# Wide products of 512 columns for the input's high and low part in three linear maps of a two-block kernel

## The chip, the cores and the metric

The kernel runs on one core of a Trainium2 chip. The metric is the device time of one execution in microseconds (us); less is better.

## The reference

The program computes two transformer-like blocks over 256 tokens of width 1024, in fp32. The first block has a hybrid mixer, an attention mixer and two layers of expert selection. The change touches only the second block, which has two layers. What matters of it is

```python
h = h + mixed @ w_out[i]
h = h + memory_cross_attention(rmsnorm_2(h, ln_x[i]), rmsnorm_2(mem, ln_mem[i]),
                               x_wq[i], x_wk[i], x_wv[i], x_wo[i], x_qnorm[i], x_knorm[i])
hn = rmsnorm_2(h, ln_mlp[i])
h = h + jnp.square(jax.nn.relu(hn @ mlp_w1[i])) @ mlp_w2[i]
```

`w_out` and `x_wo` are 1024 x 1024 (the mixer output and, at the end of the cross attention, its output), `mlp_w1` is 1024 x 4096 and `mlp_w2` is 4096 x 1024 (the perceptron).

## The kernel before, in words

Activations lie feature-major: 128 partitions, chunks of 128 features, 256 tokens (T) in the free dimension. TensorE multiplies in the type fp32r, which keeps fewer bits than fp32. So each operand is split into a high part (the value copied as fp32r) and a low part (what is left), and a product is three: high weights by high input, high weights by low input, low weights by high input. `split_steps` (L339) does this for one weight chunk `k` in lines 359, 360 and 361, each a matmul of 128x128 weights by 256 columns.

**Weights and pieces.** SyncE loads weights into a ring of three slots of 4096 columns. A slot is worked off in two pieces of 2048 columns. For each piece ScalarE (ACT) copies the high part to one of two places (`split_high`, L412 to L422), and VectorE (DVE) subtracts and writes the low part over the slot (`split_low`, L424 to L430). `split_high` of piece p waits until TensorE has finished piece p-2. A piece is 16 steps `k`, 48 products. The mixer output has 4 pieces, the cross attention output 4, `mlp1` and `mlp2` 16 each: 40 pieces per layer.

**PSUM.** There are two pools of four banks of 512 columns, "act" and "dve". A bank holds two output chunks side by side. `acquire` (L227) waits until the bank's last reader has counted; `take` waits for TensorE's count.

**Order of the work.** Each engine runs its own program in order, written out by hand. In the perceptron, `mlp_act` runs a loop over p from 2 to 33: `split_high` of piece p, then for the pair i = p-2 a Relu out of PSUM (L2796), a Square (L2801) and the copy to the high part of the activation (L2803). `mlp_dve` runs `split_low` of piece p, then the low part of the activation (L2817), and in the second half `residual_bank` (L568), which adds one bank (two chunks, 512 columns) to the residual `x` (L570). In the mixer output, `mixers_dve` does `split_low` for the last two pieces of the mixer output, then the norm of the memory (eight operations at L2653), the signal `mem_ready` that lets SyncE load the weights of `x_k` (`x_wk`) over the memory's slot, the split of the normed memory (L443), and only then the four `residual_bank`. Behind the third and the fourth of them stands a `split_low` of a piece of `x_k`. In the cross attention output, `cross_dve` alternates `split_low` and `residual_bank`; its four `split_low` are for the last two pieces of the cross attention output and the first two of `mlp1`. `x_complete` (L575) signals that `x` is whole; `block_norm_act` squares it by pairs (L528).

Of the kernel before, what the change touches and what calls it, by code (L numbers as in the profile page):

```python
# [13 lines left out]
F32 = mybir.dt.float32  # L14
# [3 lines left out]
ALU = mybir.AluOpType  # L18
# [3 lines left out]
P = 128  # L22
# [116 lines left out]
def two_blocks(nc, a, upto=99):  # L139
    ctx = ExitStack()  # L140
    with ctx:
# [21 lines left out]
        uvr, uvr_r = two_views("uvr", UV_RING * UV_W)  # L163
        xt, xt_r = two_views("xt", DC * T)
        ht, ht_r = two_views("ht", DC * T)
# [211 lines left out]

        def split_tm_steps(name, x_high, x_low, ncols, pool, reader):
# [188 lines left out]

        def residual_bank(b):  # L568

            VE.tensor_tensor(x[:, 2 * b:2 * b + 2, :], take("dve").rearrange("p (c n) -> p c n", c=2),  # L570
                x[:, 2 * b:2 * b + 2, :], ALU.add).then_inc(S["residual_in"], 1)
            VE.wait_ge(S["residual_in"], S.nth(VE, "residual_in"))
# [1436 lines left out]
        def second_places():  # L2009
# [60 lines left out]
            z.mix_high, z.mix_low = split_at_(base + 3072, 2048), split_at_(base + 5120, 2048)  # L2070
            z.mn_high, z.mn_low = split_at_(SCR_N - 2048, 2048), split_at_(after_norm[0], 2048)
# [7 lines left out]
            back(after_norm)  # L2079
            z.act_high, z.act_low = parts(r.split(D_FF // P * T)), parts(r.split(D_FF // P * T))  # L2080
            z.h_high = parts(uvr_r[:, 4096:4096 + DC * T])
            z.relu = [parts(uvr[:, 6144 + i * 512:6144 + (i + 1) * 512]) for i in range(2)]
# [134 lines left out]
        def mixers_pe(L):  # L2217
# [151 lines left out]
            split_linear("mix_out", z.mix_high, z.mix_low, DC, D, "dve", "residual_in", first="mix_split")  # L2369
# [306 lines left out]
        def cross_pe(L):  # L2676
# [30 lines left out]
            split_linear("x_o", z.h_high, h_low, DC, D, "dve", "residual_in", first="x_split")  # L2707
# [71 lines left out]
        NF = D_FF // P // 2  # L2779

        def mlp_pe(L):
            z = z2
            block_norm_pe(z.sq)
            split_linear("mlp1", z.h_high, h_low, DC, D_FF, "act", "relu_out", first="x_split")
            split_linear("mlp2", z.act_high, z.act_low, D_FF // P, D, "dve", "residual_in", first="act_split")

        def mlp_act(L):
# [3 lines left out]
            for p in range(2, 2 * NF + 2):  # L2791
                if p < 2 * NF:
                    split_high()
                if p - 2 < NF:
                    i = p - 2
# [3 lines left out]
                    if i >= 2:  # L2799
                        SE.wait_ge(S["act_split"], NF * L + i - 1)  # L2800
# [196 lines left out]
```

## Time and profile before

| | |
|---|---|
| device time, median of 3 runs | 3819.13 us (3817.52 to 3819.42) |
| the profiled execution: its own time | 3818.29 us |
| its span in the trace | 3816.5 us |
| TensorE (PE) busy | 3504.1 us, 92% |
| VectorE (DVE) busy | 2053.6 us, 54% |
| ScalarE (ACT) busy | 1758.1 us, 46% |
| mean granted TensorE clock | 0.949 of full |
| read from HBM | 560.89 MB |

The profiled execution takes 1.8 us more than its span, and 0.8 us less than the median. In a timeline row the first number is the start in us from the span's start, the second the duration in us from the first start to the last end of the merged instructions (xN is how many), then engine, line, operation, output and inputs, and in brackets the idle time before it and what ended it. In a group row the numbers behind the bar are the busy time in us and the mean of one instruction in ns. PE is the matmul, PEld the load of its weights. Busy times of matmuls overlap, so the pace is read from starts, not from durations.

### The profile page before, as it was taken

What the parts mean: (1) busy time and instruction counts of PE and PEld (TensorE: products, weight loads), DVE (VectorE), ACT (ScalarE), POOL (GpSimd) and SP (SyncE); (2) the same over time, 40 slices, a digit from 0 to 9 for tenths busy, and PEclk for the clock granted to TensorE, in tenths of its full rate; (3) what the DMA queues carried; (4) which work ended last, traced back from release to release, by engine and by line L of the source; (5) the groups of instructions that cost most, each with busy time, mean ns of one, the idle gap of its engine ahead of it and who ended that gap; (6) DMA issues with size and microseconds to landing.
All of it is one profiled execution on the core that took longest, in us unless ns stands there. A gap on an engine that the chain in (4) does not pass through costs nothing.

```text
span 3816.5 us, 55423 instructions
## 1 busy us (share of the span) xinstructions
PE 3504.1 (92%) x23038; PEld 3155.4 (83%) x23038; DVE 2053.6 (54%) x3172; ACT 1758.1 (46%) x2666; POOL 639.1 (17%) x260
## 2 busy tenths in 40 slices
PE   5898999999999899999999989988979999889799
PEld 5756999998887669999988867778869877788699
DVE  6523675647775135846555555655444456554443
ACT  3512456654444223566645543434546344344462
POOL 0000586650000004966600000000000000000000
PEclk7988999999999889999999998989999989899999
DMA  6133454457886314544465552223425522234245
GB/s 229 67 133 111 139 182 146 142 166 260 275 277 197 121 45 138 180 152 140 149 199 193 193 177 94 95 86 122 166 88 174 152 94 92 88 122 155 89 160 139
DMA packets 264701, 565.54 MB, mean 148 GB/s; under 512 B 15038, under 2 KB 91138, under 8 KB 263682
## 3 DMA queue, kind: packets, MB, share of 16 engines
q1 hardware_dynamic: 264452, 561.99, 44.3%
q8 instruction: 184, 3.01, 0.3%
q14 instruction: 65, 0.53, 0.0%
HBM read 560.89 MB, written 1.05 MB: 147 GB/s over the span
## 4 chain that ended last, share of the span: by engine, by line
PE 82%; DVE 7%; ACT 4%; DMA 2%; issue 2%; POOL 2%; SPq 0%; DVEq 0%; ACTq 0%
PE ps L359 8%; PE ps L361 8%; PE ps L360 8%; PE ps L1674 6%; PE ps L1594 6%; PE ps L1676 6%; PE ps L1675 6%; PE ps L1595 6%; PE ps L1596 6%; PE ps L286 5%; PE ps L1641 3%; POOL uvr_split L1970 2%; PE ps L741 1%; PE ps L487 1%; DVE ring_split L430 1%
## 5 line engine op out<-in xcount | busy, mean ns | idle before, releaser
L1970 POOL TENSOR_TENSOR uvr_split<-uvr,high_split 128x1024 fp32r<-128x1024 f32 x172 | 437.9, 2549 | 1192.1 <-ACT high_split L1717 1192.1
L1596 PE MATMUL ps<-consts_sb_split,uvr_split 128*128 128x256 f32 x2048 | 579.1, 283 | 0.0
L361 PE MATMUL ps<-uvr_split,ring_split 128*128 128x256 f32 (+1 forms) x1840 | 527.6, 287 | 0.0
L1717 ACT ACTIVATE high_split<-uvr 128x1024 fp32r<-128x1024 f32 x342 | 360.9, 1056 | 244.1 <-PE ps L1676 193.5
L1594 PE MATMUL ps<-consts_sb_split,high_split 128*128 128x256 f32 x1376 | 397.8, 289 | 3.2 <-ACT big L473 1.8
L1675 PE MATMUL ps<-uvr_split,hot_split 128*128 128x512 f32 x1024 | 398.9, 390 | 0.0
L1596 PEld LDWEIGHTS ps<-consts_sb_split,uvr_split 128*128 128x128 f32 x2048 | 392.0, 191 | 0.0
L473 ACT ACTIVATE big<-ps 128x512 f32<-128x512 f32 (+1 forms) x226 | 132.4, 586 | 559.7 <-PE ps L361 227.9
L1595 PE MATMUL ps<-ht_split,high_split 128*128 128x256 f32 x1376 | 389.0, 283 | 0.0
L430 DVE TENSOR_TENSOR ring_split<-big,high_split 128x2048 fp32r<-128x2048 f32 (+1 forms) x97 | 217.6, 2243 | 276.3 <-ACT high_split L422 275.6
L430 DVE TENSOR_TENSOR ring_split<-big,hot_split 128x2048 fp32r<-128x2048 f32 (+1 forms) x96 | 217.4, 2264 | 276.5 <-ACT hot_split L422 276.0
L361 PEld LDWEIGHTS ps<-uvr_split,ring_split 128*128 128x128 f32 (+1 forms) x1840 | 359.8, 196 | 0.0
L359 PE MATMUL ps<-uvr_split,high_split 128*128 128x256 f32 (+1 forms) x920 | 267.3, 291 | 24.7 <-DVE ht_split L443 20.0
L359 PE MATMUL ps<-uvr_split,hot_split 128*128 128x256 f32 (+1 forms) x920 | 268.5, 292 | 20.6 <-DVE ht_split L443 14.8
L1892 DVE TENSOR_TENSOR uvr_split<-uvr,high_split 128x1024 fp32r<-128x1024 f32 x170 | 208.2, 1225 | 122.8 <-ACT high_split L1717 121.3
L361 PE MATMUL ps<-rest_split,ring_split 128*128 128x256 f32 x960 | 274.2, 286 | 0.0
L1674 PE MATMUL ps<-high_split,hot_split 128*128 128x512 f32 x680 | 266.3, 392 | 7.3 <-DVE hot_split L1895 7.3
L1594 PEld LDWEIGHTS ps<-consts_sb_split,high_split 128*128 128x128 f32 x1376 | 263.4, 191 | 5.6 <-POOL uvr_split L1970 3.0
L1676 PE MATMUL ps<-high_split,hot_split 128*128 128x512 f32 x680 | 265.2, 390 | 0.0
L360 PE MATMUL ps<-ht_split,hot_split 128*128 128x256 f32 (+1 forms) x920 | 264.5, 287 | 0.0
L1595 PEld LDWEIGHTS ps<-ht_split,high_split 128*128 128x128 f32 x1376 | 263.7, 192 | 0.0
L360 PE MATMUL ps<-ht_split,high_split 128*128 128x256 f32 (+1 forms) x920 | 263.6, 286 | 0.0
(408 smaller groups left out, 8427.9 us busy)
## 6 DMA issues: line engine op xcount, KB each, us to landing
uvr<-peer_uv SPq DMA_DIRECT2D x512, 512.0 KB, 3.8
big<-mlp_w SPq DMA_DIRECT2D x32, 2048.0 KB, 8.9
big<-w_in SPq DMA_DIRECT2D x26, 2048.0 KB, 8.5
uvr<-mod_w SPq DMA_DIRECT2D x56, 512.0 KB, 6.6
big<-mod_w SPq DMA_DIRECT2D x10, 2048.0 KB, 9.1
big<-peer_w_q SPq DMA_DIRECT2D x8, 2048.0 KB, 8.1
big<-hy_w_in SPq DMA_DIRECT2D x7, 2048.0 KB, 8.4
big<-w_out SPq DMA_DIRECT2D x4, 2048.0 KB, 8.1
```

What stands on the lines that cost most here:

```text
L359: mm(out, wh, x_high[:, k, :], start=st, stop=False)
L360: mm(out, wh, x_low[:, k, :], start=False, stop=False)
L361: m = mm(out, wl, x_high[:, k, :], start=False, stop=en)
L430: VE.tensor_tensor(piece(p, ring_r), w, high_part(p, w).bitcast(F32), ALU.subtract)\
L1594: mm(out, w_high, x_high, start=start, stop=False, **kw)
L1595: mm(out, w_high, x_low, start=False, stop=False, **kw)
L1596: return mm(out, w_low, x_high, start=False, stop=stop, **kw)
L1674: mm(out, p_high[:, tok], expert_high(e)[:, f], start=False, stop=False, skip_group_check=True)
L1675: mm(out, p_high[:, tok], expert_low(e)[:, f], start=False, stop=False, skip_group_check=True)
L1676: m = mm(out, p_low[:, tok], expert_high(e)[:, f], start=False, stop=False, skip_group_check=True)
L1717: SE.activation(expert_high(e), expert(e), ACT.Copy).then_inc(S["expert_high"], 1)
L1970: GE.tensor_tensor(expert_low(j), expert(j), expert_high(j).bitcast(F32), ALU.subtract)\
```

## The change

In the three maps the high and the low part of the input are addressed as one operand of two halves (`high_and_low`), and the high weights multiply both in one matmul of 512 columns. Its left 256 columns in PSUM collect high by high, its right 256 high by low; the low weights' product goes onto the left half. So a bank holds one output chunk instead of two, and whoever empties it adds the halves. The wide maps use the "dve" pool alone. For this the tensors `ht` and `xt` are laid out behind `uvr` in one tensor. In `mlp1` ACT copies the right half out of PSUM, DVE adds the left half to it, squares the positive part in one operation, and ACT and DVE split the result as before; ACT's copy to the high part of a pair now stands ahead of the next `split_high`, DVE's operations for a pair behind the `split_low`. In the residual additions DVE adds both halves one after the other, each waiting for the one before. The other maps keep `split_steps`.

```diff
@@ -160,9 +160,10 @@
         SPLIT_W = D_FF // P * T
-        uvr, uvr_r = two_views("uvr", UV_RING * UV_W)
-        xt, xt_r = two_views("xt", DC * T)
-        ht, ht_r = two_views("ht", DC * T)
+        HT_AT, XT_AT = UV_RING * UV_W, UV_RING * UV_W + DC * T
+        uvr, uvr_r = two_views("uvr", XT_AT + DC * T)
+        ht, ht_r = (v[:, HT_AT:HT_AT + DC * T] for v in (uvr, uvr_r))
+        xt = uvr[:, XT_AT:XT_AT + DC * T]
         high, high_r = two_views("high", 2 * D)
@@ -375,6 +376,59 @@
+        def wide_steps(name, x_both, x_high, kc, ncols, reader, first=None, each=False, banks=None):
+            c = 0
+            while c < ncols // P:
+                i = next_slot(name)
+                by_chunks = kc > DC
+                for half, part in enumerate(slot_pieces(i)):
+                    p, w_high, w_low = next_piece(i, part)
+                    for n0 in range(0, w_low.shape[2], P):
+                        if not (by_chunks and half):
+                            b = acquire("dve")
+                        both = ps[:, b, :].rearrange("p (w t) -> p w t", w=2)
+                        for kk in range(w_low.shape[1]):
+                            k = kk + half * (kc // 2) if by_chunks else kk
+                            if first and c == 0 and k % 2 == 0:
+                                TE.wait_ge(S[first], S.nth(TE, first))
+                            st, en = k == 0, k == kc - 1
+                            wh, wl = w_high[:, kk, n0:n0 + P], w_low[:, kk, n0:n0 + P]
+                            if st:
+                                mm(both, wh, x_both[:, :, k, :], start=True, stop=False)
+                            m = mm(both[:, 0, :], wl, x_high[:, k, :], start=False, stop=False)
+                            if not st:
+                                m = mm(both, wh, x_both[:, :, k, :], start=False, stop=en)
+                        if not by_chunks or half:
+                            c += 1
+                            m.then_inc(S["tile_for_dve"], 1)
+                            if banks is not None:
+                                banks.append((b, acquired["dve"]))
+                            if c % 2 and not each:
+                                freed_by[b] = (reader, expected.get(reader, 0) + 1)
+                            else:
+                                frees(b, reader)
+                    if by_chunks and not half:
+                        m.then_inc(S["w_used"], 1)
+                        steps_used[0] += 1
+                        piece_done[p] = ("w_used", steps_used[0])
+                    else:
+                        piece_done[p] = ("tile_for_dve", acquired["dve"])
+                    if half == len(slot_pieces(i)) - 1:
+                        last_use(i, piece_done[p])
+                    yield p
+        def wide_linear(*what, **how):
+            for _ in wide_steps(*what, **how):
+                pass
+        def high_and_low(tensor, high_at, low_at, n):
+            step = low_at - high_at
+            both = tensor[:, high_at:high_at + 2 * step].rearrange("p (w n) -> p w n", w=2)
+            return both[:, :, 0:n * T].rearrange("p w (c t) -> p w c t", t=T)
         def split_tm_steps(name, x_high, x_low, ncols, pool, reader):
@@ -565,11 +619,17 @@
+        def wide_residual(c):
+            t = take("dve")
+            for half in range(2):
+                signal = "residual_in" if half and c % 2 else "dve_step"
+                VE.tensor_tensor(x[:, c, :], t[:, half * T:(half + 1) * T], x[:, c, :], ALU.add).then_inc(S[signal], 1)
+                VE.wait_ge(S[signal], S.nth(VE, signal))
         def residual_bank(b):
-            VE.tensor_tensor(x[:, 2 * b:2 * b + 2, :], take("dve").rearrange("p (c n) -> p c n", c=2),
-                x[:, 2 * b:2 * b + 2, :], ALU.add).then_inc(S["residual_in"], 1)
-            VE.wait_ge(S["residual_in"], S.nth(VE, "residual_in"))
+            wide_residual(2 * b)
+            wide_residual(2 * b + 1)
@@ -2068,6 +2128,7 @@
             z.mix_high, z.mix_low = split_at_(base + 3072, 2048), split_at_(base + 5120, 2048)
+            z.mix_both = high_and_low(rest_r, base + 3072, base + 5120, DC)
             z.mn_high, z.mn_low = split_at_(SCR_N - 2048, 2048), split_at_(after_norm[0], 2048)
@@ -2077,8 +2138,10 @@
             back(after_norm)
+            z.act_both = high_and_low(rest_r, r.at, r.at + D_FF // P * T, D_FF // P)
             z.act_high, z.act_low = parts(r.split(D_FF // P * T)), parts(r.split(D_FF // P * T))
             z.h_high = parts(uvr_r[:, 4096:4096 + DC * T])
+            z.h_both = high_and_low(uvr_r, 4096, HT_AT, DC)
             z.relu = [parts(uvr[:, 6144 + i * 512:6144 + (i + 1) * 512]) for i in range(2)]
@@ -2366,7 +2429,7 @@
             norm_pe([list(range(DC))], DC, C["ones"], z.sq)
-            split_linear("mix_out", z.mix_high, z.mix_low, DC, D, "dve", "residual_in", first="mix_split")
+            wide_linear("mix_out", z.mix_both, z.mix_high, DC, D, "residual_in", first="mix_split")
             last_use(i_, ("mem_ready", L + 1))
@@ -2704,7 +2767,7 @@
             attention_pe(4, scores, values, z.xp, z.xpt)
-            split_linear("x_o", z.h_high, h_low, DC, D, "dve", "residual_in", first="x_split")
+            wide_linear("x_o", z.h_both, z.h_high, DC, D, "residual_in", first="x_split")
@@ -2777,48 +2840,70 @@
         NF = D_FF // P // 2
+        mlp_banks = []
...
             block_norm_pe(z.sq)
-            split_linear("mlp1", z.h_high, h_low, DC, D_FF, "act", "relu_out", first="x_split")
-            split_linear("mlp2", z.act_high, z.act_low, D_FF // P, D, "dve", "residual_in", first="act_split")
+            wide_linear("mlp1", z.h_both, z.h_high, DC, D_FF, "relu_out", first="x_split", each=True,
+                        banks=mlp_banks)
+            wide_linear("mlp2", z.act_both, z.act_high, D_FF // P, D, "residual_in", first="act_split")
...
             split_x_act(h, z.h_high, "h_part")
-            for p in range(2, 2 * NF + 2):
-                if p < 2 * NF:
-                    split_high()
-                if p - 2 < NF:
-                    i = p - 2
-                    SE.activation(z.relu[i % 2], take("act").rearrange("p (c n) -> p c n", c=2),
-                        ACT.Relu).then_inc(S["relu_out"], 1)
-                    SE.wait_ge(S["relu_out"], S.nth(SE, "relu_out"))
-                    if i >= 2:
-                        SE.wait_ge(S["act_split"], NF * L + i - 1)
-                    SE.activation(z.act[i % 2], z.relu[i % 2], ACT.Square).then_inc(S["act_step"], 1)
-                    SE.wait_ge(S["act_step"], S.nth(SE, "act_step"))
-                    SE.activation(z.act_high[:, 2 * i:2 * i + 2, :], z.act[i % 2], ACT.Copy).then_inc(S["act_high"],
-                        1)
-                    SE.wait_ge(S["act_high"], S.nth(SE, "act_high"))
+            def right_half(i):
+                for u in range(2):
+                    b, n = mlp_banks.pop(0)
+                    SE.wait_ge(S["tile_for_dve"], n)
+                    SE.activation(z.relu[i % 2][:, u, :], ps[:, b, T:2 * T], ACT.Copy).then_inc(S["right_out"], 1)
+            def act_high(i):
+                SE.wait_ge(S["act_ready"], S.nth(SE, "act_ready"))
+                SE.activation(z.act_high[:, 2 * i:2 * i + 2, :], z.act[i % 2], ACT.Copy).then_inc(S["act_high"], 1)
+            for p in range(2, 2 * NF):
+                i = p - 2
+                if 1 <= i <= NF:
+                    act_high(i - 1)
+                split_high()
+                if i < NF:
+                    right_half(i)
...
             split_x_dve(h, h_low, z.h_high)
+            def relu_squared(i):
+                for u in range(2):
+                    VE.wait_ge(S["right_out"], S.nth(VE, "right_out"))
+                    v = z.relu[i % 2][:, u, :]
+                    VE.tensor_tensor(v, take("dve")[:, 0:T], v, ALU.add).then_inc(S["relu_out"], 1)
+                VE.wait_ge(S["relu_out"], S.nth(VE, "relu_out", 2))
+                if i >= 2:
+                    VE.wait_ge(S["act_split"], NF * L + i - 1)
+                v = z.relu[i % 2]
+                VE.scalar_tensor_tensor(out=z.act[i % 2], in0=v, scalar=0.0, in1=v, op0=ALU.max, op1=ALU.mult)\
+                    .then_inc(S["act_ready"], 1)
+            def act_low(i):
+                VE.wait_ge(S["act_high"], S.nth(VE, "act_high"))
+                VE.tensor_tensor(z.act_low[:, 2 * i:2 * i + 2, :], z.act[i % 2],
+                                 z.act_high[:, 2 * i:2 * i + 2, :].bitcast(F32), ALU.subtract)\
+                    .then_inc(S["act_split"], 1)
             for p in range(2, 2 * NF + 3):
+                i = p - 2
+                if 1 <= i <= NF:
+                    act_low(i - 1)
                 if p < 2 * NF:
                     split_low()
-                if p - 2 < NF:
-                    i = p - 2
-                    VE.wait_ge(S["act_high"], S.nth(VE, "act_high"))
-                    VE.tensor_tensor(z.act_low[:, 2 * i:2 * i + 2, :], z.act[i % 2],
-                                     z.act_high[:, 2 * i:2 * i + 2, :].bitcast(F32), ALU.subtract)\
-                        .then_inc(S["act_split"], 1)
-                elif p - NF >= 6 and (p - NF) % 4 == 2:
-                    residual_bank((p - NF) // 4 - 1)
+                if i < NF:
+                    relu_squared(i)
+                done = p - NF
+                if done >= 4 and done % 2 == 0:
+                    wide_residual(done // 2 - 2)
             x_complete()
```

## Rows read from the trace of the kernel before

**Rows 1.** Page: busy time of TensorE, and the chain that ended last, by engine

```profile
PE 3504.1 (92%) x23038; PEld 3155.4 (83%) x23038; DVE 2053.6 (54%) x3172; ACT 1758.1 (46%) x2666; POOL 639.1 (17%) x260
...
PE 82%; DVE 7%; ACT 4%; DMA 2%; issue 2%; POOL 2%; SPq 0%; DVEq 0%; ACTq 0%
```

**Rows 2.** Windows of the second layer's perceptron; us, busy time (count) by engine, clock, DMA

```profile
3624.00:3628.00 4.00, 3.81 (x18) 3.84 (x19) 1.85 (x4) 0.00 (x0) 0.00 (x0) 0.50 0.00 0
3632.00:3717.00 85.00, 85.00 (x711) 85.00 (x710) 42.85 (x30) 54.93 (x60) 0.00 (x0) 1.00 0.54 174
3726.00:3810.00 84.00, 84.00 (x703) 84.00 (x702) 33.89 (x17) 25.06 (x14) 0.00 (x0) 1.00 0.49 128
```

**Rows 3.** Timeline, PE, two products of 256 columns, 57 products apart

```profile
3699.83 0.28 PE L359 MATMUL ps<-uvr_split,hot_split 128*128 128x256 f32 x1
...
3706.67 0.28 PE L359 MATMUL ps<-uvr_split,hot_split 128*128 128x256 f32 x1
```

**Rows 4.** Timeline, PE, expert stage: two products of 512 columns, 48 apart

```profile
1000.20 0.39 PE L1674 MATMUL ps<-high_split,hot_split 128*128 128x512 f32 x1
...
1011.08 0.39 PE L1674 MATMUL ps<-high_split,hot_split 128*128 128x512 f32 x1
```

**Rows 5.** Timeline, ACT, first product of the perceptron: one step of its loop

```profile
3632.05 1.92 ACT L422 ACTIVATE hot_split<-big 128x2048 fp32r<-128x2048 f32 x1 [8.06 <-PE ps L361]
3633.87 0.57 ACT L2796 ACTIVATE uvr<-ps 128x512 f32<-128x512 f32 x1
...
3637.83 1.92 ACT L422 ACTIVATE high_split<-big 128x2048 fp32r<-128x2048 f32 x1 [2.06 <-PE ps L361]
```

**Rows 6.** Timeline, ACT: three splits without a wait between them

```profile
3581.37 1.67 ACT L438 ACTIVATE uvr_split<-ht 128x512 fp32r<-128x512 f32 x3
```

**Rows 7.** Timeline, DVE, the same step as in rows 5

```profile
3633.99 2.29 DVE L430 TENSOR_TENSOR ring_split<-big,hot_split 128x2048 fp32r<-128x2048 f32 x1 [8.14 <-ACT hot_split L422]
3636.20 0.68 DVE L2817 TENSOR_TENSOR rest_split<-uvr,rest_split 128x512 fp32r<-128x512 f32 x1
```

**Rows 8.** Groups by form, DVE: 128x256 out of PSUM, 128x512 in SBUF

```profile
L1870 DVE TENSOR_TENSOR big<-ps,big 128x256 f32<-128x256 f32 x144 | 61.1, 425 | 217.8 <-ACT ps L1732 217.7
...
L1926 DVE SCALAR_TENSOR_TENSOR xt<-ps,modv,xt 128x256 f32<-128x256 f32 x16 | 7.7, 484 | 0.9 <-PE ps L1695 0.4
...
L2179 DVE SCALAR_TENSOR_TENSOR big<-big 128x512 f32<-128x512 f32 x8 | 5.5, 693 | 0.3
```

**Rows 9.** Timeline, DVE: operations that each wait for the one before

```profile
2263.10 4.12 DVE L1926 SCALAR_TENSOR_TENSOR xt<-ps,modv,xt 128x256 f32<-128x256 f32 x8 [0.21 <-PE ps L1695]
```

**Rows 10.** Timeline, DVE, second layer: last residual addition of the cross attention output

```profile
3612.63 0.68 DVE L570 TENSOR_TENSOR xt<-ps,xt 128x512 f32<-128x512 f32 x1
```

**Rows 11.** Timeline, ACT, the square that waits for it

```profile
3613.41 0.63 ACT L528 ACTIVATE big<-xt 128x512 f32<-128x512 f32 x1 [1.25 <-DVE xt L570]
```

**Rows 12.** Timeline, DVE, last residual addition of the kernel

```profile
3810.54 0.69 DVE L570 TENSOR_TENSOR xt<-ps,xt 128x512 f32<-128x512 f32 x1 [7.14 <-PE ps L361]
```

**Rows 13.** Timeline, PE, second layer: first product of the mixer output, and of x_k

```profile
3432.67 0.55 PE L359 MATMUL ps<-rest_split,hot_split 128*128 128x256 f32 x1 [5.18 <-DVE rest_split L2670]
...
3466.04 0.58 PE L359 MATMUL ps<-rest_split,hot_split 128*128 128x256 f32 x1 [8.75 <-DVE ring_split L430]
```

**Rows 14.** Timeline, ACT, the same stretch

```profile
3446.19 1.92 ACT L422 ACTIVATE high_split<-big 128x2048 fp32r<-128x2048 f32 x1 [3.66 <-PE ps L361]
...
3461.68 1.91 ACT L422 ACTIVATE hot_split<-big 128x2048 fp32r<-128x2048 f32 x1 [7.41 <-DMA big<-x_wk]
...
3474.42 0.60 ACT L473 ACTIVATE big<-ps 128x512 f32<-128x512 f32 x1 [2.79 <-PE ps L361]
```

**Rows 15.** Timeline, DVE, the same stretch

```profile
3450.35 3.25 DVE L2653 SCALAR_TENSOR_TENSOR big<-big,vecs_sb 128x256 f32<-128x256 f32 x8
...
3453.83 2.50 DVE L443 TENSOR_TENSOR rest_split<-big,rest_split 128x512 fp32r<-128x512 f32 x4
3456.24 2.14 DVE L570 TENSOR_TENSOR xt<-ps,xt 128x512 f32<-128x512 f32 x3
```

## The prediction

> **What bounds the kernel now.** I read the page first: TensorE is busy 92% of the span, and 82% of the chain that ended last is its own [rows 1]. Then the windows of the stages the change touches. In the second layer's perceptron TensorE has no idle time from 3632 to 3717 and from 3726 to 3810, at a granted clock of 1.00, while ACT is busy 54.93 of 85 us and DVE 42.85 [rows 2]. So its pace sets the time there. Then the timelines for that pace: 57 products of 256 columns take 6.84 us, 0.120 us each [rows 3]; 48 products of 512 columns in the expert stage take 10.88 us, 0.2267 each [rows 4]. The second 256 columns cost 0.1067, so each product carries 0.0133 that doesn't depend on its columns. At half clock 18 weight loads take 3.84 us, 0.213 per product [rows 2], which is 256 columns at 1.2 GHz and nothing else.
>
> **What TensorE saves.** A step k goes from 3 x 0.120 = 0.360 to 0.2267 + 0.120 = 0.3467: 0.0133 saved, by one product fewer; the 768 columns stay. A piece of 16 steps goes from 5.76 to 5.55, 0.213 saved, at half clock nothing. 40 pieces in each of 2 layers give 17.1 us at the very most, 0.45% of the span. That is little, so small things elsewhere decide. No row has a wide operand made of two halves that lie apart. Its bounds: 0.213 (no fixed part) and 0.240 (two products of 256). I take 0.2267, the same columns in one product. The columns written to PSUM per step stay the same.
>
> The Trainium skill, "TensorE: Matmul & The Clock Gate", section "Back-to-back issue gap", puts the warm gap at N/2.4 + 2.5 ns. Rows 3 and 4 show 13.3 ns in place of 2.5. By the page a step would save 2.5 ns, and the sum below would be an estimated 5 us longer.
>
> **Perceptron, first product: a new loop between ACT and DVE.** This is the part that decides. Before, ACT could start the next piece's high part as soon as TensorE was done with a piece: after its step it sat idle 2.06 us [rows 5]. In the new order ACT has the copy to the high part of pair i-1 ahead of `split_high` of piece i+2. That copy waits for DVE's square of pair i-1, and this stands on DVE behind `split_low` of piece i+1, which waits for `split_high` of piece i+1. So one turn is a closed ring, and its length is:
> - ACT's copy of 128x512, then the split: 0.63, less 0.10 overlap of two operations without a wait (1.82 from start to start for 1.92 [rows 5]): 0.53 (three of them in 1.67 give 0.52 each [rows 6]);
> - from the start of `split_high` to that of `split_low`: 1.94 [rows 5, 7];
> - `split_low` to the next DVE operation: 2.21 [rows 7];
> - two additions of 128x256 out of PSUM, 0.425 each [rows 8], the first 0.35 to the next start, the second in full and 0.03 for the wait on it (0.515 a step for operations of 0.484 [rows 8, 9]): 0.81;
> - the squaring of 128x512: 0.69 [rows 8], and 0.09 to ACT (DVE ends at 3613.31, ACT starts at 3613.41 [rows 10, 11]): 0.78.
>
> Sum: 6.27 us a turn, against 5.55 that TensorE would need and 5.76 that it needs now. ACT's copies of the right halves lie beside `split_low`, DVE's subtraction beside `split_high`: both free. The ring turns 16 times, from the end of TensorE's piece 0 to `split_high` of piece 18, then 1.94 + 2.29 until piece 18 may start: 16 x 6.27 + 4.23 = 104.5 us. Before, this was 17 pieces, 97.9. So +6.6. Piece 0 starts at half clock and saves 0.12. Pieces 18 to 31 (`mlp2`) have no ring longer than 1.94 + 2.29 plus the piece before, so TensorE sets the pace: 14 x 0.213 = 3.0 saved. The last chunk's two additions, each waited for, take 2 x 0.455 = 0.91 in place of 0.69 [rows 12]: +0.2. Perceptron: +3.7 a layer.
>
> **Banks.** One chunk per bank means that TensorE can be only four chunks (two pieces) ahead of the readers, where it was eight. In `mlp1` the bank comes free 0.4 us after `split_low` of the piece that needs it: inside the ring's slack. `mlp2`: the additions run every two pieces, covered.
>
> **Mixer output: a wait for banks.** Its first product starts at 3432.67 at half clock [rows 13]; `split_high` at 3446.19 marks the end of piece 1 [rows 14]. Chunks 4 and 5 now need the banks of chunks 0 and 1. Those are emptied behind the memory's norm (3450.35) and its split, from 3456.24 [rows 15]. Four dependent additions of 0.455 take 1.82 in place of 0.68. So TensorE stands from 3446.0 to 3457.9. Now it idles anyway, but later: for 8.75 us until 3466.04, so from 3457.3 (ACT's splits wait for the weights of `x_k`, which land at 3461.7) [rows 13, 14]. After: piece 2 from 3457.9, with some 4.2 us at half clock after 12 us of standing (after the present idle time of 8.75 us it also starts at half clock), ends at about 3465.4, piece 3 at 3470.9. `x_k`'s first piece then starts at once, at full clock, and ends at 3476.7; now its result is taken at 3474.42 [rows 14]. That is +2.2 a layer. DVE's `split_low` for `x_k` stand behind additions that wait for pieces 2 and 3; they end before 3476.7. Behind x_complete ACT's squares end near 3478.0, before the sums are due at 3482.4. Bounds: 0, if something else covers it, and 4, if the half clock lasts longer.
>
> **Cross attention output.** TensorE's two saved pieces before the end of piece 1, and 0.2 of the last two, give -0.4 at the end of piece 3. Then `split_high`, `split_low` and the last pair follow on the path: four additions, 1.82 instead of 0.68 [rows 10], and ACT's last square waits for them [rows 11]: +1.1. Together +0.7 a layer.
>
> **Sum.** 2 x (3.7 + 2.2 + 0.7) = +13.2 on the profiled execution's own 3818.3: 3831.5. The median shown is 0.8 above that execution; against 3819.1 it is +0.32%. Moved tensors and views cost nothing, being addresses.
>
> **Rivals.**
> - *TensorE sets the pace in `mlp1` too.* For it: ACT is idle 2.06 us a step [rows 5] and neither engine is full. It decides if the ring is under 5.55, so if I misread the order or 0.7 us of its hops overlap. Then 30 pieces save 6.4, -6.3 a layer with the tail, and +2.9 stays from the other two maps: -6.8 in all, 3811.5, on the edge between same and faster. Against it: the ring follows from the written order, and its terms are measured. Chance 0.10.
> - *The wide product runs like two* (0.240): no saving. It would cost 28 pieces x 0.213 and about 1 more in the other maps: 3838.5. Chance 0.08.
> - *The clock falls in the ring's gaps.* TensorE would wait 0.72 in 6.27 us. Against it: the clock holds at 1.00 through the full stretches of now [rows 2], which have no such gap, so nothing excludes it. At half clock a piece takes 16 x 0.64 = 10.2. If a third of the turns ran so, 5 a layer: 2 x 5 x 4 = +40, 3871. Chance 0.05.
> - *Consecutive products overlap, so that 512 columns cost hardly more than 256.* At 0.12 a product a pair of pieces would be bound by the splits, (3.84 + 4.27)/2 = 4.06 a piece, and 14 pieces of `mlp2` would save 24 instead of 3: 2 x 21 less than my sum, 3790. Rows 4 speak against it. Chance 0.01. The Trainium skill, same page and section, has about 131 ns a product for sustained N = 512; rows 4 have 226.7.
> - *The mixer's stall is covered*, as the present idle time of 8.75 us is: 3827. Chance 0.04.
>
> **Numbers.** My forecast has 0.72. A measurement of this kernel can tell about 0.2%, 7.6 us. Faster: half of the first rival and the fourth, 0.06. Same: the other half, and my own case if most terms are smaller, 0.10. Slower: 0.84. Range: the ring's parts by the nearest rows (0.484 for an addition, or full overlap of hops) give 6.1 to 6.45, +-6 over 32 turns; the wide product -6 to +6; the mixer -4 to +4. These hardly come all at once: 3822 to 3842, which takes in the second and the last rival and leaves out 0.16 and a tail.
>
> **What would show it.** Right: in `mlp1` `split_high` starts every 6.27 us; ACT idle before the high copy waiting for DVE; TensorE with gaps of 0.7 us for DVE, pace 0.347 a step inside a piece and 5.55 a piece in `mlp2`; in the mixer output a gap of about 12 us before chunk 4 ended by the residual addition, and `x_k` following without one. Wrong: a turn of 5.55, a step at 0.36, clock under 0.95 within `mlp1`, or the gap of the mixer output missing.

## The result, and the profile after

The changed kernel takes 3833.47 us (median of 6 runs, 3825.63 to 3836.90), the kernel before 3818.05 beside it (6 runs, 3816.43 to 3819.42). The ratio is 1.0038, with a 95% interval from 1.0025 to 1.0051: slower by some 0.4%, clear of the interval. In a later set, beside some of the experiments, the same two kernels gave 1.0038 again [1.0025, 1.0050]. The forecast was 3831.5 (3822 to 3842). The profiled execution took 3830.23 us with a span of 3828.4.

The page of the changed kernel, busy time by engine and the chain that ended last, as in [rows 1]:

```profile
PE 3499.5 (91%) x21758; PEld 3080.3 (80%) x21758; DVE 2122.9 (55%) x3340; ACT 1736.9 (45%) x2666; POOL 639.5 (17%) x260
...
PE 77%; DVE 8%; ACT 6%; issue 5%; DMA 2%; POOL 2%; SPq 0%; DVEq 0%; ACTq 0%
```

TensorE has 1280 products fewer (one for each of 16 steps of 80 pieces) and is busy 4.6 us less. Its share of the chain fell from 82% to 77%; DVE, ACT and "issue" took it.

**Perceptron.** The windows of the second layer, to be held against [rows 2]: us, busy time (count) of PE, PEld, DVE, ACT and POOL, granted clock, DMA.

```profile
3640.00:3739.00 99.00, 94.52 (x523) 79.29 (x522) 68.81 (x79) 47.51 (x64) 0.00 (x0) 1.00 0.54 169
3739.00:3822.00 83.00, 82.63 (x472) 71.63 (x470) 38.10 (x29) 26.98 (x15) 0.00 (x0) 1.00 0.50 129
```

In `mlp1` TensorE now has 4.5 us of holes in 99, at a granted clock of 1.00; in `mlp2` it has almost none. The timeline of ACT and that of DVE, one turn of `mlp1`, as [rows 5] and [rows 7]:

```profile
3652.50 1.90 ACT L476 ACTIVATE hot_split<-big 128x2048 fp32r<-128x2048 f32 x1
3658.15 0.63 ACT L2864 ACTIVATE rest_split<-uvr 128x512 fp32r<-128x512 f32 x1 [3.21 <-DVE uvr L2887]
3658.69 1.90 ACT L476 ACTIVATE high_split<-big 128x2048 fp32r<-128x2048 f32 x1
```

```profile
3654.43 2.29 DVE L484 TENSOR_TENSOR ring_split<-big,hot_split 128x2048 fp32r<-128x2048 f32 x1 [1.11 <-ACT hot_split L476]
3656.64 0.75 DVE L2882 TENSOR_TENSOR uvr<-ps,uvr 128x256 f32<-128x256 f32 x2
3657.42 0.69 DVE L2887 SCALAR_TENSOR_TENSOR uvr<-uvr 128x512 f32<-128x512 f32 x1
```

`split_high` starts at 3652.50 and at 3658.69: 6.19 us a turn. ACT's copy (L2864) waits 3.21 us for DVE's square (L2887), the square stands behind two additions and the split of the weights, and that split waited for ACT. The waits of the stretch from 3640 to 3739 (who waited for whom, us in total, times, longest) have it in all 16 turns:

```profile
ACT rest_split L2864 <- DVE uvr L2887: 51.4, 16, 3.2
PE ps L399 <- DVE uvr L2882: 4.2, 12, 0.4
```

The second row is TensorE's own: it stands 0.3 to 0.4 us a turn, and 12 times what ends last is DVE's first addition, which frees the bank, and not the split of the weights.

Once `mlp1` is over, TensorE sets the pace again. ACT's timeline in `mlp2` shows pieces of 5.54 and 5.65 us, where they were 5.76:

```profile
3760.66 1.92 ACT L476 ACTIVATE hot_split<-big 128x2048 fp32r<-128x2048 f32 x1 [3.63 <-PE ps L402]
3766.20 1.92 ACT L476 ACTIVATE high_split<-big 128x2048 fp32r<-128x2048 f32 x1 [3.63 <-PE ps L402]
3771.85 1.92 ACT L476 ACTIVATE hot_split<-big 128x2048 fp32r<-128x2048 f32 x1 [3.74 <-PE ps L402]
```

**Mixer output.** TensorE, ACT and DVE in the second layer, against [rows 13 to 15]:

```profile
3462.58 0.76 PE L399 MATMUL ps<-rest_split,hot_split 128*128 128x512 f32 x1 [12.07 <-DVE uvr L627]
```

```profile
3469.78 1.92 ACT L476 ACTIVATE hot_split<-big 128x2048 fp32r<-128x2048 f32 x1 [11.11 <-PE ps L402]
3475.37 1.91 ACT L476 ACTIVATE high_split<-big 128x2048 fp32r<-128x2048 f32 x1 [3.67 <-PE ps L402]
...
3482.43 0.60 ACT L527 ACTIVATE big<-ps 128x512 f32<-128x512 f32 x1
...
3486.82 0.60 ACT L527 ACTIVATE big<-ps 128x512 f32<-128x512 f32 x1 [1.85 <-PE ps L362]
```

```profile
3458.04 0.15 DVE L2720 COPY small<-small 128x1 f32<-128x1 f32 x1
3458.23 2.49 DVE L497 TENSOR_TENSOR rest_split<-big,rest_split 128x512 fp32r<-128x512 f32 x4
3460.65 3.62 DVE L627 TENSOR_TENSOR uvr<-ps,uvr 128x256 f32<-128x256 f32 x8
```

TensorE stands 12.07 us for the residual additions (L627), which come behind the split of the normed memory. Pieces 2 and 3 end at 3469.8 and 3475.4. `x_k` follows without a gap. Its second result is taken 28.78 us after the memory's signal (3486.82 less 3458.04); before it was 26.48.

**Cross attention output.** ACT's timeline, splits behind pieces 1, 2 and 3, and the table load behind the sums of squares:

```profile
3604.78 1.92 ACT L476 ACTIVATE high_split<-big 128x2048 fp32r<-128x2048 f32 x1 [3.68 <-PE ps L402]
3611.22 1.92 ACT L476 ACTIVATE hot_split<-big 128x2048 fp32r<-128x2048 f32 x1 [4.52 <-PE ps L402]
3616.88 1.91 ACT L476 ACTIVATE high_split<-big 128x2048 fp32r<-128x2048 f32 x1 [3.75 <-PE ps L402]
...
3624.91 1.28 ACT L554 ACT_TABLE_LOAD   x1 [1.29 <-PE ps L573]
```

The third piece takes 6.44 us from split to split, 0.85 more than the one before it. TensorE's waits from 3590 to 3632 show the cause, a wait of 0.6 us for a bank (L627):

```profile
PE ps L399 <- DVE uvr L627: 0.6, 1, 0.6
```

But from the split behind the last piece to the end of the sums it is 8.03 us (3624.91 less 3616.88), and before it was 8.05.

The last addition, against [rows 12]: two of 256 columns, 0.88 in place of 0.69.

```profile
3822.30 0.88 DVE L627 TENSOR_TENSOR uvr<-ps,uvr 128x256 f32<-128x256 f32 x2 [6.21 <-PE ps L402]
```

By landmarks, each the moment at which `x` is whole or the memory's signal goes out (changed less before): in the first layer -2.43 at the signal, +2.12 behind the cross attention, +4.79 behind the perceptron; in the second +4.40, +9.58, +11.95. So a layer costs 7.2 and 7.6 us. The -2.43 at the start is chance for the most part: of the change only the first two pieces of the mixer output stand before it, worth 0.4 us at most, and kernels that are the same up to that signal reach it up to 8.8 us apart (last section).

### The profile page after: what moved, and what is told of

Same layout as the page of the kernel before. It is cut to its first block, busy times and chain, and to the rows that moved or that the text cites. A ratio compares the mean times of both kernels' runs of the same rounds, so it can differ in the third digit from the quotient of the medians.

```text
span 3828.4 us, 53127 instructions
## 1 busy us (share of the span) xinstructions
PE 3499.5 (91%) x21758; PEld 3080.3 (80%) x21758; DVE 2122.9 (55%) x3340; ACT 1736.9 (45%) x2666; POOL 639.5 (17%) x260
## 4 chain that ended last, share of the span: by engine, by line
PE 77%; DVE 8%; ACT 6%; issue 5%; DMA 2%; POOL 2%; SPq 0%; DVEq 0%; ACTq 0%
PE ps L1734 6%; PE ps L1735 6%; PE ps L1736 6%; PE ps L1654 6%; PE ps L1655 6%; PE ps L1656 6%; PE ps L287 5%; PE ps L360 4%; PE ps L402 4%; PE ps L362 4%; PE ps L361 4%; PE ps L1701 3%; PE ps L400 2%; POOL uvr_split L2030 2%; ACT high_split L476 1%
## 5 line engine op out<-in xcount | busy, mean ns | idle before, releaser
L1655 PE MATMUL ps<-uvr_split,high_split 128*128 128x256 f32 x1376 | 389.0, 283 | 0.0
L362 PE MATMUL ps<-uvr_split,ring_split 128*128 128x256 f32 x1200 | 344.2, 287 | 0.0
L1655 PEld LDWEIGHTS ps<-uvr_split,high_split 128*128 128x128 f32 x1376 | 263.7, 192 | 0.0
L476 ACT ACTIVATE high_split<-big 128x2048 fp32r<-128x2048 f32 (+1 forms) x97 | 181.6, 1872 | 145.6 <-PE ps L402 97.9
L476 ACT ACTIVATE hot_split<-big 128x2048 fp32r<-128x2048 f32 (+1 forms) x96 | 181.3, 1889 | 138.9 <-PE ps L402 98.3
L1777 ACT ACTIVATE uvr_split<-uvr 128x1024 fp32r<-128x1024 f32 x170 | 179.5, 1056 | 125.7 <-PE ps L1736 99.9
L362 PEld LDWEIGHTS ps<-uvr_split,ring_split 128*128 128x128 f32 x1200 | 234.7, 196 | 0.0
L1735 PEld LDWEIGHTS ps<-uvr_split,hot_split 128*128 128x128 f32 x1024 | 193.4, 189 | 39.8
L2030 POOL TENSOR_TENSOR uvr_split<-uvr,uvr_split 128x1024 fp32r<-128x1024 f32 x84 | 202.2, 2407 | 74.1 <-ACT uvr_split L1777 74.1
```

Of the source, the lines that this page charges most:

```text
L362: m = mm(out, wl, x_high[:, k, :], start=False, stop=en)
L476: SE.activation(high_part(p, w), w, ACT.Copy).then_inc(S["w_high"], 1)
L1655: mm(out, w_high, x_low, start=False, stop=False, **kw)
L1735: mm(out, p_high[:, tok], expert_low(e)[:, f], start=False, stop=False, skip_group_check=True)
L1777: SE.activation(expert_high(e), expert(e), ACT.Copy).then_inc(S["expert_high"], 1)
L2030: GE.tensor_tensor(expert_low(j), expert(j), expert_high(j).bitcast(F32), ALU.subtract)\
```

## The experiments

Each ratio is to the kernel before on the same chip, with its 95% interval.

**1. Both halves of the order in `mlp1` changed, the same instructions.**

```diff
# mlp_act
-if 1 <= i <= NF: act_high(i - 1)
 split_high()
 if i < NF: right_half(i)
+if 1 <= i <= NF: act_high(i - 1)
 # mlp_dve
-if 1 <= i <= NF: act_low(i - 1)
 if p < 2 * NF: split_low()
 if i < NF: relu_squared(i)
+if 1 <= i <= NF: act_low(i - 1)
```

> The changed kernel with the same instructions, but in the first product of the perceptron ACT's copy to the high part of a pair stands behind the next split of the weights, and DVE's subtraction behind its operations for the next pair. My theory, the ring between ACT and DVE: a turn falls from 6.19 to TensorE's own 5.6 us per piece, 103.3 us become 17 x 5.6 = 95.2 in each layer, about 16 us less in all: 3817. Rival, the load of the added operations or the wide product itself is what costs, not the order: it stays at 3833, and splits still start 6.2 us apart. Rival, the clock: the granted clock in the stretch is 1.00 already in the changed kernel, so nothing is left for it.

Measured: 3809.81 us, 0.9988 [0.9978, 0.9997], so 19 us below the changed kernel by the ratios. ACT's timeline, and the window of `mlp1`:

```profile
3656.95 1.92 ACT L476 ACTIVATE high_split<-big 128x2048 fp32r<-128x2048 f32 x1 [2.60 <-PE ps L402]
3658.78 0.64 ACT L2860 ACTIVATE uvr<-ps 128x256 f32<-128x256 f32 x2
3659.30 0.64 ACT L2864 ACTIVATE rest_split<-uvr 128x512 fp32r<-128x512 f32 x1
3662.55 1.92 ACT L476 ACTIVATE hot_split<-big 128x2048 fp32r<-128x2048 f32 x1 [2.61 <-PE ps L402]
```

```profile
3635.00:3715.00 80.00, 80.00 (x459) 69.71 (x458) 59.68 (x71) 43.46 (x59) 0.00 (x0) 1.00 0.58 188
```

Splits start 5.60 us apart, ACT waits for TensorE instead of DVE, and TensorE has no holes. From landmark to landmark the perceptron takes 8.4 and 7.5 us less, 16 us in all, as expected; the 19 by the ratios agree with that within their intervals. No instruction was removed, so the order alone had cost it.

**2. Mixer output narrow.**

```diff
-wide_linear("mix_out", z.mix_both, z.mix_high, DC, D, "residual_in", first="mix_split")
+split_linear("mix_out", z.mix_high, z.mix_low, DC, D, "dve", "residual_in", first="mix_split")
```

with one addition of 512 columns a pair.

> The changed kernel with the mixer output done as before (three products of 256 columns, two chunks to a bank, one addition of 512 columns a pair). My theory, the wait for banks: the gap of 12 us on TensorE in the middle of the mixer output goes, the first result of x_k is taken some 2.3 to 3.6 us earlier against the memory's signal, 5 to 7 us less in all: 3827 to 3829. Rival, the gap only takes the place of the present wait for the weights of x_k: no change, 3833, or 1 us more for the lost saving.

Measured: 3825.52 us, 1.0025 [1.0011, 1.0039]. From the memory's signal to the end of the cross attention 3.3 and 3.1 us less a layer. TensorE's timeline: the only gap there is the old one, 8.76 us before `x_k`.

```profile
3469.70 0.58 PE L360 MATMUL ps<-rest_split,hot_split 128*128 128x256 f32 x1 [8.76 <-DVE ring_split L484]
```

The intervals of 1.0025 and 1.0038 overlap; the stage's own landmarks are what carries this.

**3. Cross attention output narrow** (the same edit there).

> The changed kernel with the cross attention output done as before. My theory as predicted: the last pair's four additions are on the path, so 0.7 us a layer comes back, 1.4 in all: 3832. Rival from the trace of the changed kernel: the sums of squares behind them now wait less (TensorE had done the first six before the last square came), which gives back 1.1 us a layer, so leaving the map wide costs nothing: 3833 to 3834.

Measured: 3831.81 us, 1.0043 [1.0029, 1.0057]. Nothing comes back that shows in the ratio. From the memory's signal to the last addition it is 1.3 us less in both layers. In the first, 1.2 of that are gone behind the perceptron; in the second only 0.2 are, and there TensorE's clock held at 1.00 through the sums of squares (last section). TensorE's sums in that second layer, and below them those of experiment 1, where the map is wide and the clock held too:

```profile
3621.95 2.83 PE L573 MATMUL ps<-big,consts_sb 128*128 128x256 f32 x12 [2.67 <-ACT big L582]
3625.05 1.13 PE L573 MATMUL ps<-big,consts_sb 128*128 128x256 f32 x4 [0.28 <-ACT big L582]
```

```profile
3607.33 2.83 PE L573 MATMUL ps<-big,consts_sb 128*128 128x256 f32 x12 [2.67 <-ACT big L582]
3611.55 1.13 PE L573 MATMUL ps<-big,consts_sb 128*128 128x256 f32 x4 [1.39 <-ACT big L582]
```

The wait for the last square is 0.28 us with the narrow map and 1.39 with the wide one, 1.11 more. So at the held clock the last addition is on the path, as predicted. Where the clock fell, as it did in both layers of the kernel before and of the changed kernel, the sums take 5.34 to 5.38 us with either map.

**4. Only the perceptron wide**, in the order of experiment 1.

> Only the perceptron wide, in the order of the first of these kernels; both other maps as before. If the ring, the banks and the tail are the whole loss, TensorE's saving shows: 30 pieces a layer save 0.16 to 0.21 each, 10 to 12 us less than the kernel before: 3806 to 3809. Rival, the saving is lost elsewhere (ACT or DVE late for another piece, the norm behind the tail): 3814 or more.

Measured: 3803.90 us, 0.9970 [0.9960, 0.9979]. That is 11 us less, as expected. The profiled execution is the slowest of the ten (3812.04 us), so its span is no measure; its stages are. From the end of the perceptron's first piece to the last addition it takes 174.7 us in each layer, the kernel before 179.2: 4.5 us a layer, 9.0 in all. The product pays, once nothing stands in its way. (In the first layer the half clock lasted longer behind the cross attention, 6.7 us for the sums in place of 5.38, and that hides 2 us of it.)

**5. Only ACT's half of the order.**

> The changed kernel with only ACT's half of the reordering of the first kernel: ACT's copy to the high part stands behind the next split, DVE's subtraction of the low part stays ahead of its split. Counted the same way as the ring, by the trace of the changed kernel: from the end of TensorE's piece i ACT splits 1.82, copies two right halves 0.55, copies the high part 0.63, DVE subtracts 0.61 and splits 2.29, with hops 6.0 us until piece i+2 may start; with 5.59 for the piece itself two pieces take 11.6, so 5.8 us a piece. That is 0.2 x 16 = 3 us a layer more than with both halves reordered, 6 in all, against 8 a layer for the full ring: ratio to the kernel before about 1.000 to 1.001. Rival, it is the load or some other wait: anywhere else, for instance the full 6.2 or the free 5.6.

Measured: 3833.09 us, 1.0040 [1.0025, 1.0054]. My count was wrong. ACT's, DVE's and TensorE's timelines:

```profile
3651.44 1.92 ACT L476 ACTIVATE high_split<-big 128x2048 fp32r<-128x2048 f32 x1 [3.13 <-PE ps L402]
...
3663.76 1.92 ACT L476 ACTIVATE high_split<-big 128x2048 fp32r<-128x2048 f32 x1 [3.74 <-PE ps L402]
```

```profile
3655.06 2.29 DVE L484 TENSOR_TENSOR ring_split<-big,high_split 128x2048 fp32r<-128x2048 f32 x1
3657.26 0.75 DVE L2882 TENSOR_TENSOR uvr<-ps,uvr 128x256 f32<-128x256 f32 x2
```

```profile
3657.83 0.47 PE L399 MATMUL ps<-uvr_split,high_split 128*128 128x512 f32 x1 [0.89 <-DVE uvr L2882]
```

Two pieces take 12.32 us, one 5.60 and the other 6.72, so 6.16 each and not 5.8. The piece starts at 3657.83, 6.4 us after the end of the one two before, and not 6.0: besides the weights it waits for its bank, and so for DVE's first addition (3657.26 and 0.43), which stands behind the split. And from its start to the split behind it pass 5.9 us, 0.3 more than the pace of a piece.

**6. The first pair of the mixer output added before the memory's norm** (on top of 1).

```diff
 split_low()
 split_low()
+residual_bank(0)
 i, mem = mem_tile(L)
...
-for b in range(4):
+for b in range(1, 4):
```

> As the first of these kernels (all three maps wide, both halves reordered), and DVE adds the first pair of the mixer output before the norm of the memory instead of behind it. My theory, TensorE waits for the banks of the first pair: the gap of 12 us shrinks to about 6, a second one of under 1 us comes for the second pair's banks, the load of x_k comes 1.8 us later, and the first result of x_k follows the end of the mixer output's stage 3 to 8 us earlier than in the changed kernel; 2 to 3 us a layer less than with the pair behind the norm, 4 to 7 in all: ratio to the kernel before 0.997 to 0.998. Rival, what counts is the load of x_k, 1.8 us later: 4 us slower in all than with the pair behind the norm, ratio 1.000.

Measured: 3801.39 us, 0.9960 [0.9946, 0.9974]. TensorE's waits in the second layer from 3430 to 3480:

```profile
PE ps L399 <- DVE uvr L627: 6.2, 1, 6.2
PE ps L360 <- DVE ring_split L484: 1.7, 1, 1.7
```

The wait for banks is 6.2 instead of 12.1 us, and TensorE then waits 1.7 for `x_k`'s weights, where experiment 1 had no such wait and the kernel before 8.75. So the load, which started 1.8 us later, cost less than the banks gave back. The gain over experiment 1 was more than the 4 to 7 us expected: some 11 by the ratios, and 5.2 and 6.3 by landmarks from the memory's signal to the end of the perceptron, less the 1.8 by which that signal now comes later. The small second wait for banks that was expected does not show.

**7. Additions ahead of the splits in the cross attention output** (on top of 6): `residual_bank(b)` and `split_low()` change places.

> As the one before, and in the cross attention output DVE adds a pair ahead of its split of weights instead of behind it, so that banks come free sooner. TensorE's extra 0.85 us at the third piece of that map goes (6.44 us from split to split in the changed kernel, 5.59 without a wait), 1.7 in all. The additions at the end of the map come 2.2 us earlier, but the sums of squares behind them take TensorE's own time (they end 8.06 us after the last piece in the changed kernel and 8.09 in the kernel before, wherever the last addition stood), so no more than 0.2 a layer comes of that: about 2 us less than the kernel before this one. Rival, the last addition is on the path: 2.2 us a layer less, 4 to 6 in all.

Measured: 3801.61 us, 0.9956 [0.9939, 0.9972]: no difference that shows. `x` is whole 2.6 and 3.1 us earlier, and 2.2 and 2.4 of that are gone behind the perceptron. TensorE's sums, and the clock around them (windows as above):

```profile
3601.11 5.38 PE L573 MATMUL ps<-big,consts_sb 128*128 128x256 f32 x16 [2.67 <-ACT big L582]
```

```profile
3598.50:3601.00 2.50, 0.00 (x0) 0.00 (x0) 1.30 (x3) 2.43 (x3) 0.00 (x0) 1.00 0.56 158
3601.00:3603.00 2.00, 1.89 (x5) 1.56 (x6) 1.91 (x2) 1.89 (x3) 0.00 (x0) 0.56 1.03 391
3603.00:3605.00 2.00, 2.00 (x7) 1.61 (x6) 0.00 (x0) 0.00 (x0) 0.00 (x0) 0.58 1.08 415
```

**8. The changed kernel again.**

> The changed kernel again, beside the others on one chip, for the distances between them: ratio to the kernel before 1.003 to 1.005, some 16 to 20 us above the first kernel with both halves reordered.

Measured: 3830.53 us, 1.0038 [1.0025, 1.0050]. The distances hold: 19 us to experiment 1, and no difference to experiments 5 and 10.

**9. The first three pairs squared ahead of ACT's last split** (on top of 7).

```diff
-for _ in range(X_PIECES):
+for k in range(X_PIECES):
+    if k == X_PIECES - 1:
+        squares_act(z.sq, "residual_in", range(0, DC - 2, 2))
     split_high()
```

The perceptron's norm then squares only the last pair.

> As the kernel with the first pair early and the additions ahead of the splits, and ACT squares the first three pairs of x ahead of its last split of weights in the cross attention output instead of behind it. My theory: behind that map TensorE's 16 products of the sums (5.4 us) are on the path and start only 2.5 us after the last piece, because ACT's first square waits behind a split of 1.9 us; in the new order twelve of them start at once and only four follow the last pair. The sums end 5.4 us after the last piece in place of 8.05: 2.6 us a layer, 5 in all, ratio to the kernel before 0.994 to 0.995. Rival: the split behind the squares, or DVE's table of later waits, gives it back: ratio 0.996, as without.

Measured: 3796.10 us (3794.44 to 3798.12), 0.9947 [0.9934, 0.9961]. ACT and TensorE:

```profile
3592.13 1.94 ACT L580 ACTIVATE big<-uvr 128x512 f32<-128x512 f32 x3
3595.92 1.91 ACT L476 ACTIVATE high_split<-big 128x2048 fp32r<-128x2048 f32 x1 [1.85 <-PE ps L402]
3597.74 0.61 ACT L580 ACTIVATE big<-uvr 128x512 f32<-128x512 f32 x1
3600.36 1.28 ACT L554 ACT_TABLE_LOAD   x1 [2.01 <-DVE small L641]
```

```profile
3595.64 3.89 PE L573 MATMUL ps<-big,consts_sb 128*128 128x256 f32 x16
```

The last piece ends at 3595.9, the roots' table is loaded at 3600.36, 4.4 us later instead of 8.0. That is more than the 2.6 I had counted: TensorE no longer stands 2.67 us before the 16 products of the sums, the clock holds at 1.00, and they take 3.89 us instead of 5.38. They end at 3599.53, and the load of the table now waits for DVE's signal that `x` is whole, which stands behind a split of the weights.

**10. Only DVE's half of the order.**

> The changed kernel with only DVE's half of the reordering. ACT's copy to the high part still stands ahead of its split and waits for DVE's square of the pair before, so the ring is closed as before: splits start 6.2 us apart and the ratio to the kernel before is 1.003 to 1.005, as in the changed kernel. Rival, what closes the ring is DVE's subtraction ahead of its split: 5.6 us, ratio 0.998 to 0.999.

Measured: 3831.70 us, 1.0040 [1.0025, 1.0055]. The ring is as before, two splits 6.19 apart (and the perceptron takes 1.1 us a layer more than in the changed kernel, by a wait of 1.66 at the start of `mlp2`):

```profile
3664.04 1.90 ACT L476 ACTIVATE hot_split<-big 128x2048 fp32r<-128x2048 f32 x1
...
3670.23 1.90 ACT L476 ACTIVATE high_split<-big 128x2048 fp32r<-128x2048 f32 x1
```

**11. The kernel before with the moves of 7 and 9 in the cross attention output.**

> The kernel before (no wide product) with the two moves of the ninth kernel alone: the residual additions of the cross attention output ahead of DVE's splits, and the first three pairs squared ahead of ACT's last split. It tells how much of that kernel's gain needs no wide product. The roots behind the map start 3.6 us a layer sooner in the ninth kernel than in the seventh; by that this one should take 5 to 7 us less than the kernel before: ratio 0.998 to 0.9985, and the wide products with everything else reordered are worth the rest, some 12 us. Rival: the moves pay only beside wide products: ratio 1.000.

Measured: 3806.67 us, 0.9974 [0.9965, 0.9984]. So by the ratios about half of experiment 9's gain needs no wide product; the rest, 0.0027 or 10 us, is the wide products in an order that lets them through. By landmarks, from the memory's signal to the end of the perceptron in both layers, experiment 11 takes 7.0 us less than the kernel before and experiment 9 takes 20.5 less. So the share is between a third and a half.

## Why the prediction was right, point by point

- **The step.** 0.3467 was forecast for a step; in experiment 1 it is 0.3494 in `mlp1`, and in `mlp2` of the changed kernel pieces alternate by pairs between 5.54 and 5.65 (0.347 and 0.353). Two halves that lie apart cost 0 to 6 ns a step over the forecast. That is little for a step, but a piece saves 0.11 to 0.22 us, 0.17 in `mlp1`, where 0.213 was forecast. The rival of 0.240 for the wide product is out.
- **The ring.** 6.27 forecast, 6.19 measured. From the end of the first piece's work to the end of the kernel 3.9 us more (183.1 against 179.2), forecast 3.8 (the 3.7, and the 0.1 that the first piece saves before it). Inside it two misses cancel: piece 18 starts 5.4 us later than before where 6.6 was forecast, and from there `mlp2` gives back 1.5 and not 2.8. Experiments 1 and 10 show that the order makes it and that it closes through ACT's copy; experiment 5 shows that ACT's half alone does not free it. The rival in which TensorE keeps the pace is out, and so is the clock: 1.00 in spite of the holes. The bank that comes free 0.4 us behind the split of the weights, which the prediction put inside the ring's slack, ends TensorE's wait in 12 turns. It does not lengthen the ring, but in experiment 5 it is part of what holds the pace.
- **The mixer output.** Forecast 2.2 a layer from TensorE's 12 us for banks. The second result of `x_k` comes 2.3 us later, as forecast. Down to the first piece of the cross attention output another 1.0 (first layer) and 1.4 us (second) are lost, most of it in one burst of 16 products in the attention. The second layer's, before and after (windows as above):

```profile
3549.00:3554.40 5.40, 5.40 (x16) 4.13 (x16) 0.47 (x1) 1.97 (x2) 0.00 (x0) 0.68 0.47 184
```

```profile
3555.70:3562.00 6.30, 6.30 (x16) 4.78 (x16) 0.47 (x1) 1.97 (x2) 0.00 (x0) 0.58 0.40 156
```

It takes 6.30 us at a granted clock of 0.58 where it took 5.40 at 0.68. This goes with the shift and isn't chance: the burst takes 6.3 us in both layers of the changed kernel and of experiments 5, 8 and 10 and in the first of 1 and 3, and 5.4 in every layer with the narrow mixer output (before, 2, 4, 11). In the second layers of 1 and 3 it takes 5.3, but there the results of `x_k` come 1.1 us later still. Why the shift lengthens the stretch at half clock was not tested. The term measured 3.2 in experiment 2, so it was sized too low by 1.0.

- **The cross attention output.** Here the step failed: "ACT's last square waits for them: +1.1". It does wait, but it is not what ends last. TensorE's sums begin only behind ACT's split and take 5.4 us for all four pairs at mostly half clock, so the last square, due 1.1 us later, finds those of the first three still running. The prediction left the clock out of this step. In the other part of the step, a wait for banks (0.85 from split to split) was not named, and the two savings in it, 0.43 and 0.2, make 0.6 and not the 0.4 that was written. Net: 0.3 us more at the end of the last piece, where -0.4 was forecast, and nothing for the tail. Experiments 3 and 7 show it from both sides, and the four layers in which the clock held (the second of experiments 1, 2, 3 and 6) show the condition: there the addition was on the path, by the 1.1 us of the forecast.
- **The sum.** 13.2 forecast, 14.5 by the ratio, 14.4 by the landmarks. That it came so near is in part luck, since the terms missed in both directions (us a layer):

| | forecast | first layer | second layer |
|---|---|---|---|
| memory's signal to the first piece of the cross attention output | 2.2 | 3.0 | 3.7 |
| from there to its last piece | -0.4 | 0.4 | 0.4 |
| from there to the first piece of `mlp1` | 1.0 | -0.1 | -0.4 |
| from there to the last addition | 3.8 | 3.9 | 3.9 |
| together | 6.6 | 7.2 | 7.6 |

- **The issue gap.** In `mlp1` of experiments 1 and 4 a step takes 0.0106 us less than before, of the 0.0133 that [rows 3] and [rows 4] give, and the perceptron 4.5 us a layer less. "Back-to-back issue gap" of the Trainium skill's "TensorE: Matmul & The Clock Gate" gives 2.5 ns for a single product by itself; by that the saving would be an estimated 1.2 us a layer, and the trace does not agree. Its 131 ns for a sustained product of 512 columns was not seen either: a step of one such product and one of 256 takes 0.349.

## What to carry to other kernels

A change that takes 4% off the bounding engine's steps needs the other engines' order checked first: write down, for one turn of the loop, which instruction stands behind which and what each waits for, and see whether the chain closes on itself. In `mlp1` of the changed kernel DVE was idle 30% of the time and ACT 52%, and still the two together held the pace. Moving two small operations behind a split was worth as much as the whole saving, 16 to 19 us against the 17 it could reach at most. When a result takes twice the PSUM, count the banks against the farthest point that the reader's own program lets it fall behind.

## What the runs showed of the hardware that was not expected

- Behind the cross attention output TensorE stands 2.67 us, and the clock then falls to half at about the moment at which the sums start: 16 products take 5.38 us. Without the pause (experiments 9 and 11, both layers) they take 3.89 at a clock of 1.00. Of the 3.6 us that experiment 9 gains there, 1.5 came through the clock and the rest from the earlier start.
- That fall isn't certain. Of the 22 profiled layers with this pause it came in 18; in the second layer of experiments 1, 2, 3 and 6 the same pause was followed by a clock of 1.00 through the sums, while it fell in the first layer of the same runs.
- The changed kernel spreads over 11 us in 6 runs where the one before spreads over 3; in the sets of the experiments the kernel before itself spread over 7 to 11. Stages that no edit touches moved by up to 8.8 us between profiles: the first layer's memory signal came at 2680.09 in experiment 1 and at 2688.87 in experiment 5, whose programs are the same up to there. So spans of two single profiles say little here, and the landmarks of a stage say more. What decides the difference was not looked into.
